# Stick-breaking decoder step on 8 cores: the V phase of the first decode pair interleaved with the K phase of the second

## The chip, the cores and the metric

One Trainium2 chip, all 8 cores. Each core runs the same program on its own prompt of 2048 tokens and its own 4 of the 32 decode sequences; the cores exchange nothing. The metric is the device time of the slowest core in microseconds.

## The reference, cut to what matters

One layer: RMSNorm, one projection into q, k, v, convolution inputs and gates, stick-breaking attention beside a short gated convolution, a merge, an output projection, a SwiGLU block, a final norm. Prompt and decode tokens go through the same layer. The attention is

```python
z = jnp.einsum('bqhd,bkhd->bhqk', q, k) * (HEAD_DIM ** -0.5) + bias
log_beta = jax.nn.log_sigmoid(z)
log_1m = jnp.where(mask, jax.nn.log_sigmoid(-z), 0.0)
suffix = lax.cumsum(log_1m, axis=3, reverse=True) - log_1m
w = jnp.where(mask, jnp.exp(log_beta + suffix), 0.0)
return jnp.einsum('bhqk,bkhd->bqhd', w, v)
# decode: keys and values are read from a paged cache first
k_past = cache_k[l][page_table].reshape(n_dec, -1, SB_HEADS, HEAD_DIM)
v_past = cache_v[l][page_table].reshape(n_dec, -1, SB_HEADS, HEAD_DIM)
```

A decode sequence has 64 pages of 128 tokens, 8 heads of 64. Its cached keys are 16 MB in float32 and its values as much, so a core reads 134 MB of cache for its 4 sequences.

## The kernel before, in words

All instructions are emitted in one order by Python; each engine keeps its own share of that order as an in-order queue, and waits on semaphores where a tile that it reads or overwrites was last used by another engine or by a DMA. Dependencies are kept per buffer object. The stages are P1 (norm and transpose of x), P2 (projections and convolution), P3 (attention), P4 (gates, merge, output projection) and P5 (SwiGLU, final norm), with a barrier before P3, P4 and P5. The text calls P3 stage 3, P4 stage 4 and P5 stage 5.

**Stage 3, the prompt's attention.** The list `pairs` has 352 entries: 8 heads, 4 query groups c of 512 columns, and for each 4c+4 key blocks of 128 tokens and one of 16 (the meta tokens). Three of each group are narrower (128, 256 or 384 columns). The last loop of the stage runs over s from 0 to 353; one pass is called slot s here. It emits `S1(s)` (logits on TensorE, an exponential and a logarithm on ScalarE), `S2(s-1)` (two matmuls with triangular and all-ones matrices, an addition on VectorE, an exponential on ScalarE, and a copy of the running sum that alternates between ScalarE and VectorE), `S3(s-2)` (weights times values on TensorE), and then one call of `pd_step()`. At the group's last block the 64x512 result is copied out by ScalarE.

**Stage 3, the decode.** `pd_gen()` is a generator that emits the decode attention in small pieces; `pd_step()` asks it for the next piece once a slot. If the last piece returned "K", every third slot is skipped; after any other value no slot is. After the loop the generator is run to its end. A core's 4 sequences are handled as two pairs (`pr`), each with the 128 page rows of two sequences on the 128 partitions. For each pair:

- The query is broadcast to all partitions by a matmul into PSUM bank 7 (`PD_BANK`) and copied by ScalarE to `qb_t`.
- K phase, 64 chunks of two tokens per page (`TK` = 2, `NCH` = 64): `gather` (line 606) fetches a 128x1024 float32 chunk of cache_k by an indirect DMA issued on GpSimd, GpSimd multiplies it with the query (`tt`, line 298), and VectorE sums it over the head dimension (`k_reduce`, line 622) into `z_t`. Three chunk buffers `kch`, gathers issued two chunks ahead. The reduction of chunk ch-1 is emitted ahead of the multiplication of chunk ch. One chunk per step, "K" returned.
- Two steps between: exponential and logarithm on ScalarE, eight scans on VectorE (line 643), a small matmul into `PD_BANK`, additions, an exponential and two casts into the weights `wz`. These steps return None.
- V phase, 64 chunks: `gather` fetches a chunk of cache_v into bfloat16 buffers `vch` (three of them), TensorE multiplies 16 weight columns with 512 value columns twice (line 288, the form 128*16 128x512) and accumulates over all 128 tokens in `PD_BANK`. Each gather overwrites the buffer that the matmuls of three chunks earlier read. "V" returned.
- A copy of the result, four transposes (line 670), another copy and eight small copies into `oT`. Returns None.

Before the first pair, 128 small operations on VectorE (line 303) compute the gather indices. In slots the order is: slot 0 the indices; K phase of pair 0 in slots 1 to 96; slots 97 and 98; V phase in 99 to 162; slot 163; K phase of pair 1 in 164 to 258; slots 259 and 260; V phase in 261 to 324; slot 325; no decode from 326 on.

Helpers own most lines of the profile: matmul 288, transpose 292, activation 295, tensor_tensor 298, copy 310 (ScalarE) and 311 (VectorE), gather 606. All SBUF tiles are called arena, all PSUM banks pb.

Of the kernel before, what the change touches and what calls it, by code (L numbers as in the profile page):

```python
# [9 lines left out]
AF = mybir.ActivationFunctionType  # L10
ALU = mybir.AluOpType
AX = mybir.AxisListType
# [171 lines left out]
def build_program(phases=ALL_PHASES, cache_rows=NPHYS * 64):  # L184
    nc = bass.Bass("TRN2", target_bir_lowering=False)
    S = Sched()
# [9 lines left out]
    ck_in = din("cache_k", [cache_rows, 1024])  # L196
    cv_in = din("cache_v", [cache_rows, 1024])
# [31 lines left out]
    with es:  # L229
# [57 lines left out]
        def mm(out, lhsT, rhs, start, stop, r=(), w=(), skip=False):  # L287
            return S.emit("pe", lambda e: e.matmul(out, lhsT, rhs, start=start, stop=stop, skip_group_check=skip),  # L288
                          reads=r, writes=w)
# [4 lines left out]
        def act(out, in_, func, r=(), w=(), **kw):  # L294
            return S.emit("act", lambda e: e.activation(out, in_, func, **kw), reads=r, writes=w)  # L295

        def tt(eng, out, in0, in1, op, r=(), w=()):
            return S.emit(eng, lambda e: e.tensor_tensor(out, in0, in1, op), reads=r, writes=w)  # L298
# [6 lines left out]
        def stt(out, in0, scalar, in1, op0, op1, r=(), w=()):  # L305
            return S.emit("dve", lambda e: e.scalar_tensor_tensor(out, in0, scalar, in1, op0, op1), reads=r, writes=w)  # L306

        def cpy(eng, out, in_, r=(), w=()):
            if eng == "act":
                return S.emit("act", lambda e: e.copy(out, in_), reads=r, writes=w)  # L310
            return S.emit(eng, lambda e: e.tensor_copy(out, in_), reads=r, writes=w)  # L311
# [5 lines left out]
        ident_f = CONST.take([128, 128])  # L317
# [8 lines left out]
        sbb = CONST.take([128, 8])  # L326
        cw = CONST.take([128, 12])
        sel_f = CONST.take([NM + ND, 256])
        ustr_f = CONST.take([128, 128])
# [26 lines left out]
        b = Buf()  # L356
# [25 lines left out]
        oT = TAIL.take([128, 4, 2052], BF16)  # L382
        hTb = [Buf() for _ in range(5)]
        ycTb = [Buf() for _ in range(5)]
        oTb = [Buf() for _ in range(5)]
# [17 lines left out]
        for i in range(NT + 1):  # L403
            k = i % 2
# [97 lines left out]
        for nsub in range(4):  # L502
            for (c0, n, ci) in CH:
                pb, pbb = feat_mm(2, nsub, c0, n, hTb[ci])
                S.emit("act", (lambda o, i_: (lambda e: e.mul(o, i_, 0.125)))(qT[:, nsub, c0:c0 + n], pb[:, 0:n]),
                       reads=[pbb], writes=[qTb[ci]])
# [10 lines left out]
        for nsub in range(4):  # L517
# [7 lines left out]
            for (c0, n, ci) in [(2048, NM + ND, 4)] + CH:  # L525
                k = rr["n"] % 2
# [5 lines left out]
                if ci == 4:  # L532
                    tt("dve", u[:, 2:2 + NM], pxc[:, 0:NM], cgt[k][:, 0:NM], ALU.mult, r=[pxcb, cgtb[k]], w=[ub])
                    tt("dve", udec[:, nsub, :], pxc[:, NM:NM + ND], cgt[k][:, NM:NM + ND], ALU.mult,
                       r=[pxcb, cgtb[k]], w=[udecb])
# [5 lines left out]
                       r=[pbgb, cvtb[k]], w=[ycTb[4]])  # L541
# [21 lines left out]
        P3 = Reg(p3_start, big_end)  # L563
# [11 lines left out]
        TK = 2  # L575
        NCH = 128 // TK
        GA = Reg(GEN.start, GEN.end)
        z_t = GA.take([128, 8, 128])
        e2_t = GA.take([128, 8, 128])
        s2_t = GA.take([128, 8, 128])  # L580
        pf_t = GA.take([128, 8, 128])
        zb, e2b, s2b, pfb = Buf(), Buf(), Buf(), Buf()
        kch = [P3.take([128, TK * 512]) for _ in range(3)]
        kchb = [Buf(), Buf(), Buf()]
        vch = [P3.take([128, TK * 512], BF16) for _ in range(3)]
        vchb = [Buf(), Buf(), Buf()]
        idxa = P3.take([128, 2, NCH], I32)
        idxb = Buf()
        qb_t = P3.take([128, 512])
        qbb = Buf()  # L590
        w2_t = P3.take([128, 8, 128])
        w2b = Buf()
        wz = P3.take([128, 128, 16], BF16)
        wzb = Buf()
        tot_t = P3.take([128, 16])
        totb = Buf()
        od_t = P3.take([16, 512])
        odb = Buf()
# [6 lines left out]
        def gather(out, off, src, ob):  # L605
            return S.emit("pool", lambda e: e.indirect_dma_start(  # L606
                out=out, out_offset=None, in_=src,
                in_offset=bass.IndirectOffsetOnAxis(ap=off, axis=0)), reads=[idxb], writes=[ob], dma=True)

        def pd_gen():  # L610
            for pr in range(2):
                for ch in range(NCH):
                    ts("dve", idxa[:, pr, ch:ch + 1], ptab[:, pr:pr + 1], float(NCH), float(ch), ALU.mult, ALU.add, w=[idxb])
            mset("dve", ones_f, 1.0, w=[onesb])
            mset("pool", wz, 0.0, w=[wzb])
            yield
            for pr in range(2):
                mm(PD_BANK, sel_f[:, pr * 128:(pr + 1) * 128], qtok, True, True, r=[qtokb], w=[PD_BANKb])
                cpy("act", qb_t, PD_BANK, r=[PD_BANKb], w=[qbb])
                def k_reduce(ch_):  # L620
                    kk = ch_ % 3
                    S.emit("dve", (lambda o, i_: (lambda e: e.tensor_reduce(o, i_, AX.X, ALU.add)))(  # L622
                        z_t[:, :, ch_ * TK:(ch_ + 1) * TK].rearrange("p h t -> p t h"),
                        kch[kk].rearrange("p (t h d) -> p t h d", t=TK, h=8)), reads=[kchb[kk]], writes=[zb])

                gather(kch[0], idxa[:, pr, 0:1], ck_in, kchb[0])
                gather(kch[1], idxa[:, pr, 1:2], ck_in, kchb[1])
                for ch in range(NCH):
                    k = ch % 3
                    if ch >= 1:  # L630
                        k_reduce(ch - 1)
                    k3 = kch[k].rearrange("p (t n) -> p t n", t=TK)
                    tt("pool", k3, k3, qb_t.unsqueeze(1).broadcast_to([128, TK, 512]), ALU.mult,
                       r=[kchb[k], qbb], w=[kchb[k]])
                    if ch + 2 < NCH:
                        gather(kch[(ch + 2) % 3], idxa[:, pr, ch + 2:ch + 3], ck_in, kchb[(ch + 2) % 3])
                    yield "K"
                k_reduce(NCH - 1)
                stt(z_t, z_t, 0.125, sbb.unsqueeze(2).broadcast_to([128, 8, 128]), ALU.mult, ALU.add, r=[zb], w=[zb])
                act(e2_t, z_t, AF.Exp, r=[zb], w=[e2b])  # L640
                act(s2_t, e2_t, AF.Ln, r=[e2b], w=[s2b], bias=1.0)
                for h in range(8):
                    S.emit("dve", (lambda o, d0, d1: (lambda e: e.tensor_tensor_scan(o, d0, d1, 0.0, ALU.mult, ALU.add)))(
                        pf_t[:, h, :], ones_f, s2_t[:, h, :]), reads=[s2b, onesb], writes=[pfb])
                cpy("dve", tot_t[:, 0:8], pf_t[:, :, 127], r=[pfb], w=[totb])
                yield
                mm(PD_BANK[:, 0:8], ustr_f, tot_t[:, 0:8], True, True, r=[totb], w=[PD_BANKb])
                tt("dve", tot_t[:, 8:16], tot_t[:, 0:8], PD_BANK[:, 0:8], ALU.add, r=[totb, PD_BANKb], w=[totb])
                tt("dve", w2_t, pf_t, s2_t, ALU.subtract, r=[pfb, s2b], w=[w2b])
                tt("dve", w2_t, w2_t, z_t, ALU.add, r=[w2b, zb], w=[w2b])  # L650
                tt("dve", w2_t, w2_t, tot_t[:, 8:16].unsqueeze(2).broadcast_to([128, 8, 128]), ALU.subtract,
                   r=[w2b, totb], w=[w2b])
                act(e2_t, w2_t, AF.Exp, r=[w2b], w=[e2b])
                cpy("dve", wz[0:64, :, 0:8], e2_t[0:64].rearrange("p h t -> p t h"), r=[e2b], w=[wzb])
                cpy("dve", wz[64:128, :, 8:16], e2_t[64:128].rearrange("p h t -> p t h"), r=[e2b], w=[wzb])
                yield
                gather(vch[0], idxa[:, pr, 0:1], cv_in, vchb[0])
                gather(vch[1], idxa[:, pr, 1:2], cv_in, vchb[1])
                for ch in range(NCH):
                    k = ch % 3  # L660
                    for t in range(TK):
                        tok = ch * TK + t
                        mm(PD_BANK[0:16, :], wz[:, tok, :], vch[k][:, t * 512:(t + 1) * 512], tok == 0, tok == 127,
                           r=[wzb, vchb[k]], w=[PD_BANKb])
                    if ch + 2 < NCH:
                        gather(vch[(ch + 2) % 3], idxa[:, pr, ch + 2:ch + 3], cv_in, vchb[(ch + 2) % 3])
                    yield "V"
                cpy("act", od_t, PD_BANK[0:16, :], r=[PD_BANKb], w=[odb])
                for hq in range(4):
                    S.emit("pe", (lambda o, i_: (lambda e: e.transpose(o, i_, ident_f[0:16, 0:16])))(  # L670
                        PD_BANK[:, hq * 16:(hq + 1) * 16], od_t[:, hq * 128:(hq + 1) * 128]), reads=[odb], writes=[PD_BANKb])
                cpy("act", odT.rearrange("p a b -> p (a b)"), PD_BANK[:, 0:64], r=[PD_BANKb], w=[odTb])
                for h in range(8):
                    hq, hp = h // 2, h % 2
                    src = odT[hp * 64:(hp + 1) * 64, hq, h:h + 9:8]
                    cpy("dve", oT[hp * 64:(hp + 1) * 64, hq, 2048 + 2 * pr:2048 + 2 * pr + 2], src,
                        r=[odTb], w=[oTb[4]])
                yield

        pdg = pd_gen() if run_pd else iter(())  # L680

# [361 lines left out]
```

How the kernel before makes its waits and increments, by code:

```python
        def replay(ename, handle):  # L140
# [13 lines left out]
                        val = d.semval  # L154
                    if key not in waits or waits[key][1] < val:
                        waits[key] = (sem, val)
                if ins.is_dma and ins.dval > 16:
                    key = ("d", ins.eng, ins.didx % DMA_K[ins.eng])
                    val = ins.dval - 16
                    if key not in waits or waits[key][1] < val:
                        waits[key] = (ins.dsem, val)
                for key, (sem, val) in waits.items():
                    if waited.get(key, 0) < val:
                        handle.wait_ge(sem, val)
                        waited[key] = val
                r = ins.fn(handle)
                if ins.is_dma:
                    r.then_inc(ins.dsem, 16)
                elif ins.needs_inc:
                    r.then_inc(sems[ename], 1)
            if ename in dcnt:
                K = DMA_K[ename]
                n = dcnt[ename]
                for k in range(min(K, n)):
                    uses = (n - 1 - k) // K + 1
                    handle.wait_ge(dsems[ename][k], 16 * uses)
```

## Time and profile before

| what | us |
|---|---|
| median of 3 timed runs (lowest, highest) | 2172.98 (2172.81, 2186.11) |
| the profiled execution's own time | 2171.19 |
| its span, core 0 (the slowest) | 2169.6 |
| busy: PE, DVE, ACT, POOL | 1676.4, 804.4, 928.0, 674.4 |
| spans of the 8 cores | 2150.2 to 2169.6 |
| mean granted TensorE clock of the cores | 0.783 to 0.790 |

PE is TensorE's matmuls, PEld its weight loads, DVE is VectorE, ACT ScalarE, POOL GpSimd. A clock of 1.00 is 2.4 GHz, 0.50 is 1.2 GHz. All rows below are of core 0. In waits, "A <- B" is the idle time of A that B's end closed. Stage 3 lies between some 369 and 1245 us.

### The profile page before, as it was taken

How to read it: one execution, taken by the hardware profiler on the slowest of the kernel's cores; microseconds unless marked ns; L12 is line 12 of the kernel's file. 1: busy time of each engine (PE TensorE's matmuls, PEld its weight loads, DVE VectorE, ACT ScalarE, POOL GpSimd, SP SyncE). 2: the span in 40 equal slices, each digit the busy share in tenths (PEclk: the TensorE clock that was granted, in tenths of full speed). 3: DMA queues.
4: the chain of work that ended last, by engine and by line, in shares of the span. 5: the costliest groups of instructions: out<-in, count | busy, mean ns of one | idle time of the engine just before them, and what ended most of it. 6: DMA issues, size and time to landing. Idle time of an engine off the chain costs nothing.

```text
span 2169.6 us, 24518 instructions; the slowest of 8 cores (2150.2 to 2169.6 us)
## 1 busy us (share of the span) xinstructions
PE 1676.4 (77%) x6868; PEld 612.6 (28%) x6868; DVE 804.4 (37%) x1382; ACT 928.0 (43%) x1702; POOL 674.4 (31%) x514
## 2 busy tenths in 40 slices
PE   1598961788868888876878838989616999679998
PEld 0243420111112111111222113334313444334443
DVE  2310441677754356766343402222231222332222
ACT  2332101788868778887787801111021111221111
POOL 0000220999934369996342011111011110001000
PEclk9999985555569855555796559999857999889999
DMA  8225000444448744443775092112278652325601
GB/s 151 80 115 96 6 1 11 145 152 149 146 79 118 107 118 152 146 146 102 107 116 74 1 151 72 40 58 78 69 158 104 76 75 64 117 34 65 78 30 50
DMA packets 127239, 197.17 MB, mean 91 GB/s; under 512 B 15520, under 2 KB 78772, under 8 KB 127108
## 3 DMA queue, kind: packets, MB, share of 16 engines
q0 software_dynamic: 102288, 144.30, 35.4%
q1 hardware_dynamic: 24820, 51.30, 6.9%
q8 instruction: 61, 1.00, 0.2%
q14 instruction: 70, 0.57, 0.1%
HBM read 247.45 MB, written 25.30 MB: 126 GB/s over the span
## 4 chain that ended last, share of the span: by engine, by line
PE 51%; DMA 20%; POOL 15%; issue 6%; DVE 5%; ACT 2%; SPq 1%; DVEq 0%; ACTq 0%; POOLq 0%
PE pb L288 50%; POOL arena L298 12%; DMA arena<-cache_v,arena 7%; DMA arena<-x 4%; POOL arena L606 3%; DMA arena<-w_in 2%; DMA cs<-arena 2%; DMA arena<-w_down 2%; DVE arena L298 2%; ACT arena L295 2%; DMA arena<-cache_k,arena 1%; PE pb L292 1%; DMA arena<-w_gate 1%; DVE arena L302 1%; ACT arena L310 1%
## 5 line engine op out<-in xcount | busy, mean ns | idle before, releaser
L288 PE MATMUL pb<-arena 128*128 128x512 bf16 (+9 forms) x6588 | 1642.5, 389 | 345.9 <-ACT arena L310 60.8
L288 PEld LDWEIGHTS pb<-arena 128*128 128x128 bf16 (+4 forms) x6588 | 586.3, 101 | 1400.3 <-issue 922.1
L298 DVE TENSOR_TENSOR arena<-pb,arena 128x512 f32<-128x512 f32 (+7 forms) x656 | 425.3, 653 | 999.6 <-PE pb L288 666.0
L295 ACT ACTIVATE arena<-arena 128x512 bf16<-128x512 f32 (+7 forms) x780 | 473.5, 628 | 350.9 <-DVE arena L298 219.6
L298 POOL TENSOR_TENSOR arena<-arena 128x1024 f32<-128x1024 f32 (+2 forms) x168 | 344.2, 2049 | 246.7 <-DVE arena L298 197.7
L295 ACT ACTIVATE arena<-pb 128x512 f32<-128x512 f32 (+1 forms) x190 | 97.4, 513 | 484.0 <-PE pb L288 482.6
L295 ACT ACTIVATE arena<-pb,arena 128x512 f32<-128x512 f32 (+5 forms) x384 | 231.0, 602 | 43.7 <-PE pb L288 40.9
L622 DVE TENSOR_REDUCE arena<-arena 128x16 f32<-128x1024 f32 x128 | 155.9, 1218 | 87.4 <-POOL arena L298 87.3
L606 POOL DMA_INDIRECT arena<-cache_v,arena x128 | 120.3, 940 | 204.7 <-PE pb L288 199.1
L310 ACT COPY arena<-pb 128x512 f32<-128x512 f32 (+6 forms) x221 | 113.3, 514 | 135.7 <-PE pb L288 100.9
L292 PE MATMUL pb<-arena 128*128 128x128 bf16 (+2 forms) x272 | 33.1, 298 | 137.2 <-DVE arena L302 94.9
L285 POOL DMA_DIRECT2D arena<-w_gate x22 | 19.3, 879 | 376.3 <-PE pb L288 376.3
L606 POOL DMA_INDIRECT arena<-cache_k,arena x128 | 125.8, 983 | 28.9 <-POOL arena L298 17.6
L311 DVE COPY arena<-pb 128x512 f32<-128x512 f32 (+3 forms) x160 | 94.6, 591 | 6.4 <-PE pb L288 4.5
L295 ACT ACT_TABLE_LOAD x8 | 10.3, 1283 | 178.7 <-PE pb L288 159.9
L285 POOL DMA_DIRECT2D arena<-w_in x10 | 8.8, 883 | 227.5 <-PE pb L288 186.6
L292 PEld LDWEIGHTS pb<-arena 128*128 128x128 bf16 (+2 forms) x272 | 25.4, 135 | 145.4 <-issue 145.4
L306 DVE SCALAR_TENSOR_TENSOR arena<-arena 128x512 f32<-128x512 f32 (+3 forms) x59 | 50.2, 851 | 35.3 <-POOL arena L302 24.3
L302 POOL TENSOR_SCALAR arena<-arena 128x512 f32<-128x512 f32 x16 | 25.0, 1565 | 72.6 <-DVE arena L298 72.6
L311 DVE CAST arena<-pb 128x512 bf16<-128x512 f32 (+1 forms) x17 | 11.7, 691 | 78.9 <-ACT arena L310 78.9
L310 ACT CAST arena<-pb 64x512 bf16<-64x512 f32 (+2 forms) x52 | 28.1, 549 | 26.5 <-PE pb L288 26.2
L303 DVE TENSOR_SCALAR arena<-arena 128x1 int32<-128x1 int32 x128 | 7.9, 145 | 57.6 <-DMA cs<-arena 57.4
(26 smaller groups left out, 135.0 us busy)
## 6 DMA issues: line engine op xcount, KB each, us to landing
arena<-x SPq DMA_DIRECT2D x32, 512.0 KB, 4.1
arena<-w_gate POOLq DMA_DIRECT2D x22, 512.0 KB
arena<-w_up POOLq DMA_DIRECT2D x22, 512.0 KB
arena<-w_in POOLq DMA_DIRECT2D x10, 1024.0 KB
x1s<-arena SPq DMA_DIRECT2D x16, 512.0 KB, 2.9
arena<-x1s SPq DMA_DIRECT2D x16, 512.0 KB, 8.8
y<-arena SPq DMA_DIRECT2D x16, 512.0 KB, 2.6
arena<-w_down POOLq DMA_DIRECT2D x4, 1408.0 KB
```

Of the source, the lines that this page charges most:

```text
L285: return S.emit(q, lambda e: e.dma_start(out=out, in_=in_, **kw), reads=r, writes=w, dma=True)
L288: return S.emit("pe", lambda e: e.matmul(out, lhsT, rhs, start=start, stop=stop, skip_group_check=skip), reads=r, writes=w)
L292: return S.emit("pe", lambda e: e.transpose(out, in_, ident), reads=r, writes=w)
L295: return S.emit("act", lambda e: e.activation(out, in_, func, **kw), reads=r, writes=w)
L298: return S.emit(eng, lambda e: e.tensor_tensor(out, in0, in1, op), reads=r, writes=w)
L302: return S.emit(eng, lambda e: e.tensor_scalar(out, in0, s1, None, op0), reads=r, writes=w)
L303: return S.emit(eng, lambda e: e.tensor_scalar(out, in0, s1, s2, op0, op1), reads=r, writes=w)
L306: return S.emit("dve", lambda e: e.scalar_tensor_tensor(out, in0, scalar, in1, op0, op1), reads=r, writes=w)
L310: return S.emit("act", lambda e: e.copy(out, in_), reads=r, writes=w)
L311: return S.emit(eng, lambda e: e.tensor_copy(out, in_), reads=r, writes=w)
L606: return S.emit("pool", lambda e: e.indirect_dma_start(out=out, out_offset=None, in_=src, in_offset=bass.IndirectOffsetOnAxis(ap=off, axis ...
L622: S.emit("dve", (lambda o, i_: (lambda e: e.tensor_reduce(o, i_, AX.X, ALU.add)))(z_t[:, :, ch_ * TK:(ch_ + 1) * TK].rearrange("p h t -> p ...
```

## The change

`pd_gen` is taken apart into `Kph`, `MID`, `Vph` and `FIN` with the same instructions, each pair's query has a tile of its own (`qb_t1`), both broadcasts are emitted in the first step, and the steps of `Vph(0)` and `Kph(1)` are taken together, one of each per step, with "K" returned while the K side is not done. The K gathers of pair 1 and the V gathers of pair 0 go through the same queue (POOL) and keep their own three buffers each. The other helper functions, `pd_step` and the attention loop stay as they are.

```diff
+        qb_t1 = P3.take([128, 512])
+        qbs = [qb_t, qb_t1]
+        qbbs = [qbb, Buf()]
+
+        def Kph(pr):
+            gather(kch[0], idxa[:, pr, 0:1], ck_in, kchb[0])
+            gather(kch[1], idxa[:, pr, 1:2], ck_in, kchb[1])
+            for ch in range(NCH):
+                k = ch % 3
+                if ch >= 1:
+                    k_reduce(ch - 1)
+                k3 = kch[k].rearrange("p (t n) -> p t n", t=TK)
+                tt("pool", k3, k3, qbs[pr].unsqueeze(1).broadcast_to([128, TK, 512]), ALU.mult,
+                   r=[kchb[k], qbbs[pr]], w=[kchb[k]])
+                if ch + 2 < NCH:
+                    gather(kch[(ch + 2) % 3], idxa[:, pr, ch + 2:ch + 3], ck_in, kchb[(ch + 2) % 3])
+                yield "K"
+            k_reduce(NCH - 1)
+
+        def MID(pr):
...
+            yield "M"
...
+            yield "M"
+
+        def Vph(pr):
+            gather(vch[0], idxa[:, pr, 0:1], cv_in, vchb[0])
+            gather(vch[1], idxa[:, pr, 1:2], cv_in, vchb[1])
+            for ch in range(NCH):
+                k = ch % 3
+                for t in range(TK):
+                    tok = ch * TK + t
+                    mm(PD_BANK[0:16, :], wz[:, tok, :], vch[k][:, t * 512:(t + 1) * 512], tok == 0, tok == 127,
+                       r=[wzb, vchb[k]], w=[PD_BANKb])
+                if ch + 2 < NCH:
+                    gather(vch[(ch + 2) % 3], idxa[:, pr, ch + 2:ch + 3], cv_in, vchb[(ch + 2) % 3])
+                yield "V"
+
         def pd_gen():
...
             mset("pool", wz, 0.0, w=[wzb])
-            yield
             for pr in range(2):
                 mm(PD_BANK, sel_f[:, pr * 128:(pr + 1) * 128], qtok, True, True, r=[qtokb], w=[PD_BANKb])
-                cpy("act", qb_t, PD_BANK, r=[PD_BANKb], w=[qbb])
...
+                cpy("act", qbs[pr], PD_BANK, r=[PD_BANKb], w=[qbbs[pr]])
+            yield "K"
+            yield from Kph(0)
+            yield from MID(0)
+            gv, gk = Vph(0), Kph(1)
+            while True:
+                a_ = next(gv, "done")
+                b_ = next(gk, "done")
+                if a_ == "done" and b_ == "done":
+                    break
+                yield "K" if b_ != "done" else "V"
+            FIN(0)
+            yield "M"
+            yield from MID(1)
+            yield from Vph(1)
+            FIN(1)
+            yield "M"
```

## Rows read from the trace of the kernel before

**Rows 1.** Page, part 4: chain that ended last, by engine, then by line.

```profile
PE 51%; DMA 20%; POOL 15%; issue 6%; DVE 5%; ACT 2%; SPq 1%; DVEq 0%; ACTq 0%; POOLq 0%
PE pb L288 50%; POOL arena L298 12%; DMA arena<-cache_v,arena 7%; DMA arena<-x 4%; POOL arena L606 3%; DMA arena<-w_in 2%; DMA cs<-arena 2%; DMA arena<-w_down 2%; DVE arena L298 2%; ACT arena L295 2%; DMA arena<-cache_k,arena 1%; PE pb L292 1%; DMA arena<-w_gate 1%; DVE arena L302 1%; ACT arena L310 1%
```

**Rows 2.** Windows of stage 3; columns: length, busy us (instructions) per engine, PEclk, DMA share, GB/s.

```profile
376.20:602.70 226.50, 184.94 (x418) 41.51 (x418) 156.01 (x222) 185.06 (x338) 211.22 (x127) 0.50 0.46 149
602.70:624.20 21.50, 7.72 (x17) 1.83 (x15) 14.62 (x22) 9.88 (x15) 5.21 (x4) 0.50 0.25 37
624.20:775.30 151.10, 124.42 (x403) 30.73 (x403) 56.55 (x104) 122.99 (x225) 59.18 (x63) 0.86 0.75 114
775.30:786.30 11.00, 9.09 (x19) 2.04 (x17) 4.00 (x12) 8.14 (x15) 2.29 (x1) 0.50 0.00 1
786.30:1008.60 222.30, 183.80 (x404) 40.40 (x405) 155.51 (x215) 184.09 (x330) 208.00 (x126) 0.50 0.46 147
1008.60:1029.00 20.40, 7.96 (x17) 1.84 (x16) 14.74 (x22) 9.91 (x15) 4.56 (x4) 0.50 0.25 39
1029.00:1180.00 151.00, 127.56 (x408) 31.44 (x407) 55.31 (x104) 121.44 (x226) 57.29 (x61) 0.83 0.74 107
1180.00:1186.70 6.70, 4.49 (x13) 1.19 (x11) 3.32 (x12) 4.78 (x9) 0.00 (x0) 0.50 0.00 1
1186.70:1239.40 52.70, 49.05 (x100) 10.07 (x101) 23.94 (x38) 49.46 (x85) 0.00 (x0) 0.50 0.00 1
1202.70:1212.00 9.30, 8.41 (x24) 2.48 (x25) 4.57 (x10) 8.19 (x18) 0.00 (x0) 0.50 0.00 0
```

**Rows 3.** Timeline of POOL, first K phase: start, us, instruction, idle before.

```profile
383.01 0.98 POOL L606 DMA_INDIRECT arena<-cache_k,arena  x1 [0.15 <-issue]
384.01 2.35 POOL L298 TENSOR_TENSOR arena<-arena 128x1024 f32<-128x1024 f32 x1
386.52 0.98 POOL L606 DMA_INDIRECT arena<-cache_k,arena  x1 [0.16 <-POOL arena L298]
```

**Rows 4.** Groups of POOL in the first K phase, 376.2 to 602.7.

```profile
L298 POOL TENSOR_TENSOR arena<-arena 128x1024 f32<-128x1024 f32 x63 | 148.7, 2360 | 4.5 <-DMA arena<-cache_k,arena 3.0 <-DVE arena L622 0.2
L606 POOL DMA_INDIRECT arena<-cache_k,arena x64 | 63.0, 984 | 17.5 <-POOL arena L298 9.0 <-DVE arena L314 7.5 <-DVE arena L298 0.5
```

**Rows 5.** Waits in the first K phase: total us, times, longest.

```profile
DVE arena L622 <- POOL arena L298: 44.5, 44, 4.0
```

**Rows 6.** Waits, then V matmuls, of the first V phase, 624.2 to 775.3.

```profile
POOL arena L606 <- PE pb L288: 101.6, 61, 16.9
...
PE pb L288 <- DMA arena<-cache_v,arena: 20.0, 32, 1.7
...
L288 PE MATMUL pb<-arena 128*16 128x512 bf16 x126 | 43.6, 432 | 20.9 <-DMA arena<-cache_v,arena 20.0 <-issue 0.7
```

**Rows 7.** Pieces of the chain around the first V phase: start, us, what.

```profile
598.62 4.36 DMA arena<-cache_k,arena
...
767.07 6.42 DMA arena<-cache_v,arena
```

**Rows 8.** Timeline of POOL, end of the first K phase.

```profile
605.61 0.98 POOL L606 DMA_INDIRECT arena<-cache_v,arena  x1
606.90 0.94 POOL L606 DMA_INDIRECT arena<-cache_v,arena  x1 [0.30 <-issue]
608.14 0.94 POOL L606 DMA_INDIRECT arena<-cache_v,arena  x1 [0.30 <-issue]
```

**Rows 9.** Timeline of POOL, start of the second K phase.

```profile
784.01 2.35 POOL L298 TENSOR_TENSOR arena<-arena 128x1024 f32<-128x1024 f32 x1 [13.50 <-ACT arena L310]
```

**Rows 10.** Timeline of DVE, start of stage 3.

```profile
367.11 7.78 DVE L303 TENSOR_SCALAR arena<-arena 128x1 int32<-128x1 int32 x127 [0.24 <-issue]
```

**Rows 11.** Groups in the slots without decode, 1186.7 to 1239.4.

```profile
L288 PE MATMUL pb<-arena 128*128 128x512 bf16 x40 | 22.4, 607 | 3.2 <-ACT arena L310 2.9 <-DVE arena L311 0.3
...
L295 ACT ACTIVATE arena<-pb,arena 128x512 f32<-128x512 f32 (+5 forms) x25 | 16.2, 646 | 0.1
```

More of the change, by code:

```diff
@@ L608, in gather, with k_reduce @@
                 in_offset=bass.IndirectOffsetOnAxis(ap=off, axis=0)), reads=[idxb], writes=[ob], dma=True)
+        qb_t1 = P3.take([128, 512])
+        qbs = [qb_t, qb_t1]
+        qbbs = [qbb, Buf()]
+        def k_reduce(ch_):
+            kk = ch_ % 3
+            S.emit("dve", (lambda o, i_: (lambda e: e.tensor_reduce(o, i_, AX.X, ALU.add)))(
+                z_t[:, :, ch_ * TK:(ch_ + 1) * TK].rearrange("p h t -> p t h"),
+                kch[kk].rearrange("p (t h d) -> p t h d", t=TK, h=8)), reads=[kchb[kk]], writes=[zb])
@@ new lines, in MID @@
+        def MID(pr):
+            stt(z_t, z_t, 0.125, sbb.unsqueeze(2).broadcast_to([128, 8, 128]), ALU.mult, ALU.add, r=[zb], w=[zb])
+            act(e2_t, z_t, AF.Exp, r=[zb], w=[e2b])
+            act(s2_t, e2_t, AF.Ln, r=[e2b], w=[s2b], bias=1.0)
+            for h in range(8):
+                S.emit("dve", (lambda o, d0, d1: (lambda e: e.tensor_tensor_scan(o, d0, d1, 0.0, ALU.mult, ALU.add)))(
+                    pf_t[:, h, :], ones_f, s2_t[:, h, :]), reads=[s2b, onesb], writes=[pfb])
+            cpy("dve", tot_t[:, 0:8], pf_t[:, :, 127], r=[pfb], w=[totb])
+            yield "M"
+            mm(PD_BANK[:, 0:8], ustr_f, tot_t[:, 0:8], True, True, r=[totb], w=[PD_BANKb])
+            tt("dve", tot_t[:, 8:16], tot_t[:, 0:8], PD_BANK[:, 0:8], ALU.add, r=[totb, PD_BANKb], w=[totb])
+            tt("dve", w2_t, pf_t, s2_t, ALU.subtract, r=[pfb, s2b], w=[w2b])
+            tt("dve", w2_t, w2_t, z_t, ALU.add, r=[w2b, zb], w=[w2b])
+            tt("dve", w2_t, w2_t, tot_t[:, 8:16].unsqueeze(2).broadcast_to([128, 8, 128]), ALU.subtract,
+               r=[w2b, totb], w=[w2b])
+            act(e2_t, w2_t, AF.Exp, r=[w2b], w=[e2b])
+            cpy("dve", wz[0:64, :, 0:8], e2_t[0:64].rearrange("p h t -> p t h"), r=[e2b], w=[wzb])
+            cpy("dve", wz[64:128, :, 8:16], e2_t[64:128].rearrange("p h t -> p t h"), r=[e2b], w=[wzb])
+            yield "M"
@@ new lines, in FIN @@
+        def FIN(pr):
+            cpy("act", od_t, PD_BANK[0:16, :], r=[PD_BANKb], w=[odb])
+            for hq in range(4):
+                S.emit("pe", (lambda o, i_: (lambda e: e.transpose(o, i_, ident_f[0:16, 0:16])))(
+                    PD_BANK[:, hq * 16:(hq + 1) * 16], od_t[:, hq * 128:(hq + 1) * 128]), reads=[odb], writes=[PD_BANKb])
+            cpy("act", odT.rearrange("p a b -> p (a b)"), PD_BANK[:, 0:64], r=[PD_BANKb], w=[odTb])
+            for h in range(8):
+                hq, hp = h // 2, h % 2
+                src = odT[hp * 64:(hp + 1) * 64, hq, h:h + 9:8]
+                cpy("dve", oT[hp * 64:(hp + 1) * 64, hq, 2048 + 2 * pr:2048 + 2 * pr + 2], src,
+                    r=[odTb], w=[oTb[4]])
@@ L615, in pd_gen @@
             mset("pool", wz, 0.0, w=[wzb])
-            yield
             for pr in range(2):
                 mm(PD_BANK, sel_f[:, pr * 128:(pr + 1) * 128], qtok, True, True, r=[qtokb], w=[PD_BANKb])
-                cpy("act", qb_t, PD_BANK, r=[PD_BANKb], w=[qbb])
[L620 to L678, printed above, removed]
```

## Prediction

> **What bounds the kernel now.** The profiled execution took 2171.2 us, of which core 0 spans 2169.6; the median of the three timed runs is 2173.0, so 1.8 us are added to a sum made on the trace. A measurement of this kernel can tell about 1% (22 us) from no change.
>
> I read the chain that ended last first [rows 1]: TensorE carries half of it, but the next largest piece is GpSimd's multiplication (12%), then the gather of cache_v (7%). Both lie in stage 3, so I cut stage 3 into windows at the starts of its slots (the first exponential of slot s on ScalarE) [rows 2]. By the generator's own rule the first K phase fills slots 1 to 96, the first V phase 99 to 162, the second K phase 164 to 258, the second V phase 261 to 324, and slots 327 to 353 carry attention alone. Decode thus ends some 26 slots before attention does: what sets stage 3 is the sum of all slots, each at the rate of its own limit, not the length of the decode chain.
>
> Rates from rows 2: K0, slots 2 to 97, 226.5 us / 95 = 2.38 us a slot, K1 222.3 / 93 = 2.39, clock 0.50. There POOL is busy 211.2 of 226.5 us and GpSimd repeats a fixed pattern [rows 3, 4]: a multiplication of 2.36 us, a gap of 0.16, a gather of 0.98, a gap of 0.02: 3.51 us a chunk, which at two chunks in three slots is 2.35 us a slot. VectorE waits for it in the reduction (44.5 us, [rows 5]). This phase is bound by GpSimd.
>
> V0, slots 100 to 163, takes 151.1 / 63 = 2.40 us a slot, at a mean clock of 0.86. GpSimd is idle for 101.6 us waiting for TensorE [rows 6] and only some 38% busy; TensorE waits 20 us for landings of up to 6.4 us [rows 6, 7]. The slots without decode, 327 to 351, take 52.7 / 24 = 2.20 us (24 first exponentials and one of another kind are the 25 of [rows 11]), with ScalarE 49.5 us busy and at clock 0.50 [rows 2]. So a whole V chunk beside attention costs only 0.2 to 0.3 us more than attention alone: the V phase is already nearly hidden, and the engine that it leaves idle is exactly the one that bounds the K phase.
>
> **The change, part by part.** The new order is: K0 in slots 1 to 96 as before; MID(0) as before; then 64 steps that each carry a V chunk of pair 0 and a K chunk of pair 1. Such a step returns "K", so they are throttled to two in three slots and fill slots 99 to 193. Then FIN(0) and MID(1) (195 to 197), the V phase of pair 1 (198 to 261), FIN(1), and free slots from 264 on: 87 up to slot 351, where there were 24.
>
> (1) A merged step on GpSimd. Its queue runs V gather, multiplication, K gather. All are in the trace: 2.36 + 0.16 + 0.98 as before, then a gap of 0.30 before a gather that follows another, and 0.94 for the V gather [rows 8], then 0.02: 4.76 us. Without the gap between gathers, 4.46; with no gap at all 4.28 (lower end). I take 4.76, since both gathers shown behind another one have the 0.30. The chunk-0 multiplication and its gathers run during MID(0), since nothing there waits for TensorE. From about 627 us 62 periods follow (295 us); the last two steps lack both gathers (-4.4). Slots 100 to 194 then take about 294 us, or 3.13 us a slot.
>
> Does something else bind a merged pair of steps and its three slots (9.5 us)? TensorE: 3 x 184.9/95 = 5.8 us of attention at half clock plus two chunks, each two matmuls at 0.43 us in V0 [rows 6] and at most 0.61 at half clock [rows 11], = 7.6 to 8.3. ScalarE: 3 x 1.95 = 5.8. VectorE: 3 x 156/95 = 4.9, reductions included. DMA: a K chunk takes 0.46 x 3.51 = 1.6 us of the 16 engines, a V chunk 0.75 x 2.40 = 1.8 [rows 2], together 3.4 of 4.76, a share of 0.72, no higher than V0's 0.75. A K gather has some 7 us until its multiplication; landings took 4.4 for K and up to 6.4 for V [rows 7]. All have room. So the attention slots in this phase wait for VectorE, which waits for GpSimd in the reduction.
>
> (2) The added wait: V gather ch+2 overwrites the buffer that the matmuls of ch-1 read, so GpSimd now waits for TensorE in the phase that it bounds, and the multiplication is queued behind it. The lower end is 0. The nearest row is V0, 101.6 us over 61 gathers = 1.67 us each [rows 6], the upper end. I take 0: matmuls ch-1 are issued ahead of the reduction of ch-2, which is let go when multiplication ch-2 ends, while GpSimd reaches V gather ch+2 about 6.2 us after that (0.16 + 0.98 + 0.30 + 0.94 + 2.38 + 0.16 + 0.98 + 0.30), over two slots of attention's own pace.
>
> (3) Removed: K1 (93 slots, 222.3), V0 (63 slots, 151.1) and the three slots between them (11.0) [rows 2]: 384.4 us. In those three GpSimd idled 13.5 us before its first multiplication, behind the broadcast of q [rows 9]; that goes and is inside the 11.0. The second broadcast moves to slot 0, where the index arithmetic on VectorE (7.78 us, 127 instructions, [rows 10]) lies beside it and holds the first gather anyway: taken as 0. Its upper end is what those three slots cost over three free ones, 11.0 - 6.3 = 4.7 us; below 0 it can't go, since no work leaves slot 0. What is late next at the end of V0 is FIN(0), which now sits before MID(1).
>
> (4) Added: the merged phase, 94 slots, 294 us; two slots with FIN(0), 6.7 us as after V1 [rows 2]; and 63 more slots of attention alone. Their pace: five slots around a change of column group take 9.3 us (1.87 each) [rows 2], the other 19 of the 24 take 43.4 (2.28). A head has 20 of the first kind and 24 of the second: 92.1 / 44 = 2.09. The 63 take 132 us. Ends: 1.87 and 2.28, -14 and +12 us. The clock was 0.50 in the free slots before, and I expect it to be so again.
>
> (5) Unchanged: both MIDs (21.5 and 20.4), the V phase of pair 1 (151.0), the end of it (6.7), and stages 4 and 5, which start behind a barrier. GpSimd's weight loads for stage 4 wait for that barrier, so its earlier idleness buys nothing.
>
> Sum: 294 + 6.7 + 132 - 384.4 = +48 us. Stage 3 ends near 1292 us instead of 1244, the span is about 2218, the profiled run about 2219, and the median 2221 us.
>
> In one sentence: 64 V gathers of 1.24 us each are moved from an idle GpSimd to a fully busy one (+79 us at most), and the slots that they leave save only 0.3 us each.
>
> **A rule weighed.** A gather's issue holds GpSimd 0.94 to 0.98 us [rows 3, 8], with the next multiplication only after it. The Trainium skill's page "DMA: Bandwidth & Descriptors", section "Anatomy of one DMA — SWDGE (gpsimd) path", calls descriptor generation small, its cost only showing after many descriptors. By that, V gathers would be almost free beside the multiplication, which is rival C's mechanism. The trace of these 128-row gathers does not agree.
>
> **Rivals.** A: the forecast. B: the added wait is real. If TensorE reaches matmuls ch-1 later than 6.2 us after multiplication ch-2 ends, GpSimd, VectorE and TensorE wait in a ring. For it: V0's 1.67 us a gather. Against: there the wait is TensorE's pace with GpSimd otherwise empty. Price: 63 x (4.46 + 1.67 - 4.76) = +86 us on top, at half of it +43: 2264 to 2307 us.
>
> C, the other side, faster: the V gather's time on GpSimd disappears behind the multiplication and the merged step stays at 3.51 us. Its place is the merged phase; it saves 63 x (294/63 - 3.51) = 73 us against A, giving -25: 2148 us. It decides once a merged step takes under 294/63 - 48/63 = 3.9 us, that is, a V gather under some 0.4 us. Against it: no gather in 128 K chunks overlaps a multiplication.
>
> D: A's terms all at their low end (period 4.28: -24; free slot 1.87: -14): +10, 2183 us, within 1%.
>
> E, that the throttle doesn't apply to merged steps: each returns "K" while the K side lives, so it applies; if it did not, 64 slots would still take about 300 us, and 32 more free slots would be added (+67). I give it no weight of its own beyond B's.
>
> **How the numbers follow.** A 0.76, B 0.12, C 0.04, D 0.08. Forecast 2221. The range leaves out C, D and the worse half of B with a little of A: low 2196 (period about 4.4 with free slots near 2.0), high 2264 (period about 5.2 with free slots at 2.28, or half of B). Faster by over 1%: C, 0.04. Within 1%: D, 0.08. Slower by over 1%: A and B, 0.88.
>
> **What would show it.** Right: in the merged window POOL busy about nine tenths with a period near 4.7 us; VectorE's reduction waiting for GpSimd more per chunk than now; clock 0.50 and 160 to 170 GB/s; slots of 3.1 us; a POOL row that is empty for the last 180 us of stage 3 at 2.1 us a slot; stages 4 and 5 as long as before. GpSimd waiting for TensorE in total near the second V phase's 97 us and little in the merged window. Wrong: a period under 4 us (C); long waits of the gathers for TensorE in the merged window (B); free slots well off 2.1 us; a difference outside stage 3.

## The result, and the profile after

| | before | changed |
|---|---|---|
| median of ten timed runs, us | 2172.9 | 2213.8 |
| ratio, 95% interval | | 1.0187 [1.0161, 1.0214] |
| the pair timed once more on another chip, ratio | | 1.0225 [1.0203, 1.0247] |
| the profiled execution: slowest core's span, us | 2169.6 | 2212.2 |
| stage 3, mean of 8 cores (index arithmetic to the first weight load of stage 4), us | 878.0 | 924.7 |
| stages 4 and 5, mean of 8 cores, us | 918.7 | 911.0 |

Ratios leave out the runs in which one die was held at a lower clock. The kernel became 1.9% slower, 41 us, and 2.3% or 49 us on the second chip. The forecast was slower by 48 us.

The windows of stage 3 of the changed kernel, cut at the same kind of slot starts as [rows 2] and on the same core 0 (span 2204.9 us; the slowest core of this run is core 4). Columns as there: length, busy us (instructions) of PE, PEld, DVE, ACT, POOL, then PEclk, DMA share, GB/s.

```profile
378.60:606.30 227.70, 185.41 (x418) 41.65 (x419) 156.37 (x222) 184.90 (x338) 211.43 (x127) 0.50 0.46 148
606.30:630.20 23.90, 7.80 (x17) 1.83 (x15) 16.61 (x22) 9.80 (x16) 11.37 (x8) 0.50 0.42 100
630.20:924.10 293.90, 224.06 (x539) 45.63 (x539) 156.11 (x217) 188.36 (x335) 264.45 (x184) 0.58 0.71 163
924.10:930.50 6.40, 4.62 (x13) 1.30 (x12) 4.06 (x6) 5.06 (x9) 4.46 (x4) 0.50 0.20 44
930.50:950.10 19.60, 8.07 (x17) 1.85 (x16) 14.75 (x29) 9.53 (x13) 0.76 (x1) 0.50 0.21 35
950.10:1100.20 150.10, 124.13 (x399) 30.69 (x398) 57.28 (x102) 124.35 (x224) 57.49 (x61) 0.88 0.75 107
1100.20:1107.00 6.80, 4.26 (x15) 1.28 (x14) 3.31 (x11) 5.04 (x11) 0.00 (x0) 0.74 0.00 0
1107.00:1288.80 181.80, 169.14 (x379) 37.24 (x379) 81.00 (x143) 169.52 (x309) 0.00 (x0) 0.50 0.00 1
```

The lines are slots 2 to 97 (K phase of pair 0), 97 to 100 (MID), 100 to 194 (merged), 194 to 196, 196 to 199 (MID), 199 to 262 (V phase of pair 1), 262 to 264, and 264 to 351 without decode. The third line is the change: 94 slots in 293.9 us, 3.13 us each, GpSimd busy for 264.5 of it (90%). The last is 87 slots in which GpSimd has no work, 2.09 us each: 24 were there before, and 63 are what the V slots of pair 0 turned into.

GpSimd's timeline inside the merged phase (start, us, instruction, idle before), to be held against [rows 3, 8]:

```profile
700.82 0.98 POOL L606 DMA_INDIRECT arena<-cache_k,arena  x1 [0.16 <-issue]
702.11 0.95 POOL L606 DMA_INDIRECT arena<-cache_v,arena  x1 [0.30 <-issue]
703.05 2.38 POOL L298 TENSOR_TENSOR arena<-arena 128x1024 f32<-128x1024 f32 x1
705.59 0.98 POOL L606 DMA_INDIRECT arena<-cache_k,arena  x1 [0.16 <-issue]
706.88 0.95 POOL L606 DMA_INDIRECT arena<-cache_v,arena  x1 [0.30 <-DMA arena<-cache_k,arena]
```

The 0.30 us before a V gather are put down now to issue, now to a DMA or to VectorE, but they are the same 0.30 us as between two gathers that waited for nothing [rows 8]: the gap is read by its size, not by the name behind it. Over the whole merged window, GpSimd's groups and then, in a second fence, the waits that matter:

```profile
L298 POOL TENSOR_TENSOR arena<-arena 128x1024 f32<-128x1024 f32 x62 | 146.9, 2369 | 0.5
L606 POOL DMA_INDIRECT arena<-cache_k,arena x61 | 59.8, 980 | 10.0 <-issue 7.0 <-DMA arena<-cache_k,arena 2.4 <-PE pb L288 0.6
L606 POOL DMA_INDIRECT arena<-cache_v,arena x61 | 57.8, 947 | 24.5 <-DVE arena L616 10.4 <-issue 7.6 <-PE pb L288 6.3
```

```profile
DVE arena L616 <- POOL arena L298: 109.4, 52, 3.1
...
PE pb L288 <- DMA arena<-cache_v,arena: 18.1, 18, 2.5
...
POOL arena L606 <- PE pb L288: 6.8, 3, 6.3
```

From one K gather to the next it is 705.59 - 700.82 = 4.77 us: multiplication, 0.16, K gather, 0.30, V gather, with no idle time that isn't the same gap each time. VectorE's reduction (L616 now) waits 109.4 us for the multiplication, where it was 44.5 in the K phase before [rows 5]. The gathers wait 6.8 us for TensorE. Of these 6.3 are one wait that ends as the phase begins, for the matmuls of the first chunk, which wait for the weights `wz`. In the V phase before it was 101.6 us [rows 6].

### The profile page after: what moved, and what is told of

It reads as the page before. It is cut to its first block, busy times and chain, and to the rows that moved or that the text cites. A ratio compares the mean times of both kernels' runs of the same rounds, so it can differ in the third digit from the quotient of the medians.

```text
span 2212.2 us, 24397 instructions; the slowest of 8 cores (2188.5 to 2212.2 us)
## 1 busy us (share of the span) xinstructions
PE 1679.2 (76%) x6748; PEld 612.8 (28%) x6868; DVE 809.0 (37%) x1382; ACT 929.2 (42%) x1702; POOL 676.3 (31%) x514
## 4 chain that ended last, share of the span: by engine, by line
PE 52%; DMA 16%; POOL 12%; DVE 8%; issue 6%; ACT 4%; SPq 1%; DVEq 0%; ACTq 0%; POOLq 0%
PE pb L288 51%; POOL arena L298 10%; DMA arena<-cache_v,arena 4%; DMA arena<-x 4%; DVE arena L298 3%; DVE arena L616 3%; ACT arena L295 2%; DMA cs<-arena 2%; DMA arena<-w_in 2%; POOL arena L606 2%; DMA arena<-w_down 2%; ACT arena L310 2%; PE pb L292 1%; DVE arena L302 1%; DMA arena<-w_gate 1%
## 5 line engine op out<-in xcount | busy, mean ns | idle before, releaser
L295 ACT ACTIVATE arena<-arena 128x512 bf16<-128x512 f32 (+6 forms) x780 | 474.8, 628 | 377.8 <-DVE arena L298 245.8
L616 DVE TENSOR_REDUCE arena<-arena 128x16 f32<-128x1024 f32 x128 | 156.1, 1220 | 155.2 <-POOL arena L298 154.3
L310 ACT COPY arena<-pb 128x512 f32<-128x512 f32 (+3 forms) x221 | 113.3, 513 | 135.1 <-PE pb L288 106.0
```

## The experiments

The theory: a V gather costs GpSimd 1.24 us, and the change moves 64 of them into a phase whose length is GpSimd's alone, out of one in which GpSimd stood idle; a GpSimd-bound phase has a fixed length, whatever number of attention slots lies beside it. Its rivals: a ring of waits through TensorE, the second stream of gathers, or the issue of a gather being cheap and the loss elsewhere. All windows below are of core 0.

**e1, the V gathers taken out of the merged phase** from chunk 3 on, 61 of 64 (the matmuls stay; they read old values, so the first pair's output is not computed).

```diff
-                if ch + 2 < NCH:
+                if ch + 2 < NCH and (pr == 1 or ch < 1):
                     gather(vch[(ch + 2) % 3], idxa[:, pr, ch + 2:ch + 3], cv_in, vchb[(ch + 2) % 3])
```

> The changed kernel without the V gathers of pair 0 from chunk 3 on; the matmuls stay and read old values, so this part of the decode output is left out. My theory (a V gather holds GpSimd 1.24 us in a phase that GpSimd bounds): the merged step falls from 4.76 to 3.51 us, slots 100 to 194 take 221 to 226 us instead of 294, clock 0.50, and the time is about 70 us under the changed kernel, near 2144 us. If the issue of a gather were cheap and the loss came from elsewhere (traffic, waits for TensorE): under 15 us saved. If TensorE at half clock became the next limit (8.2 us for three slots and two V chunks): the merged slots take 2.6 us or more, 245 us in all, and the time is near 2165 us.

The time was 2157.9 us in the one run, beside 2179.7 for the kernel before on that chip: 22 us under it, where the changed kernel is 41 to 49 over it on the two chips on which it ran. That is 14 us over the 2144 expected; the kernel before took 7 us more on this chip than on the first one. Slots 100 to 194, window of this kernel:

```profile
632.20:854.00 221.80, 183.08 (x530) 43.76 (x539) 154.45 (x216) 183.72 (x335) 203.41 (x122) 0.77 0.46 145
```

94 slots took 221.8 us instead of 293.9, 72 us or 1.18 us for each of the 61 gathers left out; stage 3 was 857.1 us on the mean of the cores, 68 under the changed kernel. The period is back at a K chunk's. What I had wrong is the clock: its mean was 0.77, not 0.50, so the third outcome (TensorE at half clock becoming the limit) was not put to the test. The rival that a gather's issue is cheap falls. This run alone can't tell a gather's issue from its traffic, since both went. The groups of the changed kernel above can: in the merged window GpSimd's idle time put down to landings of cache_k is 2.4 us, nearly all of it the usual gap, and its multiplication takes 2.37 us against 2.36 before.

**e2, a merged step in every second slot**, instead of two of three.

```diff
-                yield "K" if b_ != "done" else "V"
+                yield "KV" if b_ != "done" else "V"
...
+            if not force and pd_state["ph"] == "KV" and pd_state["n"] % 2 == 0:
+                return True
```

> The changed kernel with the merged steps in every second slot instead of two of three: 64 steps over slots 99 to 224. My theory (the merged phase lasts 64 periods of 4.76 us whatever attention does, so attention slots put beside it are free): slots 100 to 225 take 295 to 305 us, as long as 94 slots did, about 2.4 us a slot, and 31 slots of 2.1 us vanish from the tail: 55 to 62 us under the changed kernel, 2152 to 2159 us, which is also 14 to 21 us under the kernel before. Rival (interleaving itself slows attention to 3.1 us a slot through shared traffic or the ring of waits): the phase grows to over 350 us and nothing or little is saved, 2200 us or more.

**e6, a merged step in every slot.**

```diff
-                yield "K" if b_ != "done" else "V"
+                yield "V"
```

> The changed kernel with a merged step in every slot, the other direction from e2_half. My theory: the 63 slots 100 to 163 take 290 to 296 us, 4.65 us each, as long as 94 and 125 slots did; the tail gains 32 slots of 2.1 us; 67 us over the changed kernel, near 2285 us. Rival (the period depends on how much attention runs beside it): the phase gets shorter than 280 us, and the time lies under 2270 us.

The merged window of e2 (slots 100 to 225), then, in a second fence, that of e6 (slots 100 to 163) and its slots without decode (232 to 351):

```profile
627.60:923.70 296.10, 249.18 (x661) 56.63 (x671) 183.97 (x267) 246.25 (x444) 264.80 (x185) 0.69 0.71 163
```

```profile
623.80:917.50 293.70, 179.33 (x403) 33.00 (x403) 126.88 (x167) 130.49 (x225) 264.39 (x184) 0.51 0.69 164
1098.10:1348.60 250.50, 233.53 (x516) 50.86 (x517) 111.85 (x194) 234.42 (x422) 0.00 (x0) 0.50 0.00 1
```

These are the plainest lines of the study. With 63, 94 and 125 attention slots beside them, the 63 merged chunks take 293.7, 293.9 and 296.1 us, and POOL is busy 264.4, 264.5 and 264.8. The length belongs to GpSimd; up to 125 attention slots in it are free. e2 took 2159 and 2164 us, against 2174 to 2183 for the kernel before on that chip, and its stage 3 was 863.8 us against 878.0 before and 924.7 changed: 61 us less than the changed kernel by moving 31 slots. e6 took 2283.0 in its one run, its stage 3 992.5, 68 us more by 32 slots the other way. Both expectations hold to a few us.

**e3, the new code with V and K phase one after the other**, so that only the second query tile and the early broadcasts are left of the change.

```diff
                 a_ = next(gv, "done")
-                b_ = next(gk, "done")
-                if a_ == "done" and b_ == "done":
+                if a_ == "done":
                     break
-                yield "K" if b_ != "done" else "V"
+                yield "V"
             FIN(0)
             yield "M"
+            yield from gk
```

> The changed kernel's code with V phase and K phase in sequence again; what stays of the change is the second query tile and both broadcasts in slot 0. My theory (those parts are worth nothing or a little): slots 163 to 166 shrink from 11.0 to 7 to 9 us, the start grows by 0 to 3 us, the time lies within 5 us of the kernel before, 2168 to 2175 us. If the early broadcasts or the new tile were part of the loss, the time stays above 2185 us.

Measured 1.0006 [0.9981, 1.0030], stage 3 878.3 us against 878.0. The parts other than the interleaving are worth nothing that can be measured. A detail was missed: the three slots 163 to 166 did not shrink. GpSimd's timeline of e3 there:

```profile
775.67 2.35 POOL L298 TENSOR_TENSOR arena<-arena 128x1024 f32<-128x1024 f32 x1 [3.90 <-DMA arena<-cache_k,arena]
778.16 0.98 POOL L606 DMA_INDIRECT arena<-cache_k,arena  x1
779.16 2.36 POOL L298 TENSOR_TENSOR arena<-arena 128x1024 f32<-128x1024 f32 x1
786.90 0.97 POOL L606 DMA_INDIRECT arena<-cache_k,arena  x1 [5.38 <-DVE arena L616]
```

The first multiplication indeed starts earlier, after 3.9 us of waiting for its gather's landing instead of 13.5 behind the broadcast [rows 9], but the gain is handed back at 786.90, where GpSimd waits 5.4 us for a reduction that stands in VectorE's queue. The window is 11.0 us as before.

**e4, the kernel before with K steps in three of five slots.** If the theory holds, the same cure works without interleaving: the 26 slots left over at the end are spread over the two K phases.

```diff
-            if not force and pd_state["ph"] == "K" and pd_state["n"] % 3 == 0:
+            if not force and pd_state["ph"] == "K" and pd_state["n"] % 5 in (0, 3):
```

> The kernel before with K steps in three of five slots instead of two of three: each K phase covers 106 slots, decode ends in slot 347. My theory (a K phase lasts 64 periods of 3.51 us, 225 us, and attention slots beside it are free until it is attention that binds, at 2.1 us a slot): each K phase takes 225 to 240 us for 106 slots instead of 229 for 96, 20 or so free slots of 2.1 us vanish, and the time is 2130 to 2155 us. Rival (a slot that carries a K step costs 2.38 us by itself, through VectorE's reduction and TensorE at half clock): the K phases grow to 252 us each and nothing is gained, 2170 us or more.

0.9813 [0.9789, 0.9838], 2139.2 us: faster than before. Its first K phase (slots 2 to 108) and first V phase (111 to 174):

```profile
379.40:612.50 233.10, 201.61 (x458) 45.91 (x465) 165.88 (x239) 206.63 (x378) 213.25 (x128) 0.50 0.46 145
632.30:782.40 150.10, 121.38 (x392) 30.51 (x398) 57.17 (x102) 124.91 (x223) 59.14 (x63) 0.87 0.76 113
```

106 slots take 233.1 us where 95 took 226.5: 11 more slots for 6.6 us. At 2.20 us a slot the phase is close to, not quite at, attention's own 2.09; the reduction's wait for GpSimd fell from 44.5 to 18.9 us.

**e8 and e10, e4 with four V buffers**, run twice.

```diff
-        vch = [P3.take([128, TK * 512], BF16) for _ in range(3)]
+        vch = [P3.take([128, TK * 512], BF16) for _ in range(4)]
...
+                gather(vch[2], idxa[:, pr, 2:3], cv_in, vchb[2])
...
-                    k = ch % 3
+                    k = ch % 4
...
-                    if ch + 2 < NCH:
-                        gather(vch[(ch + 2) % 3], idxa[:, pr, ch + 2:ch + 3], cv_in, vchb[(ch + 2) % 3])
+                    if ch + 3 < NCH:
+                        gather(vch[(ch + 3) % 4], idxa[:, pr, ch + 3:ch + 4], cv_in, vchb[(ch + 3) % 4])
```

> e4_k3of5 with four buffers for V and gathers three chunks ahead. If the V phase's 0.3 us a slot over free slots is the landing time of a gather (5 to 6 us for three slots), V slots go from 2.38 to 2.1 to 2.25 us, and the time falls by 15 to 30 us under e4_k3of5. If it is TensorE's two more matmuls or the 16 engines' bandwidth (share 0.75), V slots stay at 2.35 to 2.4 us and nothing moves.

> The kernel of e8_four_v_buffers again, on the same chip as e9_spread_four, as its partner: V slots of 2.07 to 2.10 us, K slots of 2.18 to 2.21 us, a ratio of 0.964 to 0.969 to the kernel before.

0.9662 [0.9641, 0.9683] and 0.9660 [0.9635, 0.9686], 2095.5 and 2100.3 us. The first V phase of e8, slots 111 to 174, then, in a second fence, TensorE's waits for landings in this phase, of e4 and of e8:

```profile
628.30:759.00 130.70, 111.36 (x399) 29.63 (x397) 57.22 (x102) 121.40 (x224) 58.07 (x62) 0.98 0.83 129
```

```profile
PE pb L288 <- DMA arena<-cache_v,arena: 19.9, 33, 1.2
PE pb L288 <- DMA arena<-cache_v,arena: 0.3, 1, 0.3
```

63 V slots in 130.7 us, 2.07 each, down from 2.38: the phase lost 19.4 us, and TensorE's waits for landings 19.6. That puts the whole surcharge of the V phase down to the landing time of a gather against three buffers. The granted clock rose with it, from 0.87 to 0.98, and no run holds the one and moves the other. Neither the two further matmuls nor the DMA engines cost anything that can be seen at a share of 0.83. The gain was larger than expected: stage 3 is 801.6 us on the mean of the cores against 838.9 for e4, 37 us less where 15 to 30 had been named. In e10 the V slots took 2.11 and 2.12 us and the K slots 2.22 and 2.17, each 0.01 or 0.02 beyond what was expected.

**e7 and e9, the interleaved version with its slots spread**: K steps in three of five slots, merged steps in two of five; e9 has the four V buffers as well.

```diff
-                yield "K" if b_ != "done" else "V"
+                yield "KV" if b_ != "done" else "V"
...
-            if not force and pd_state["ph"] == "K" and pd_state["n"] % 3 == 0:
-                return True
+            if not force and pd_state["ph"] == "K" and pd_state["n"] % 5 in (0, 3):
+                return True
+            if not force and pd_state["ph"] == "KV" and pd_state["n"] % 5 not in (1, 4):
+                return True
```

> The changed kernel with K steps in three of five slots and merged steps in two of five, so that GpSimd's 4.76 us stand beside 2.5 slots of attention. My theory: no phase is then bound by GpSimd; the 158 merged slots take 2.1 to 2.25 us each (332 to 356 us), and the time is 2125 to 2145 us, as e4_k3of5 or a little better, since one V phase less pays its 0.3 us a slot. Rival (merging costs attention something of its own, the wait on TensorE or the second stream of gathers): merged slots at 2.4 us or more, 380 us, over 2160 us.

> e7_spread (interleaved) with the four V buffers of e8_four_v_buffers (sequential), beside a repeat of the latter: is interleaving worth anything once neither GpSimd's rate nor the landings bind a phase? My theory: no. Attention's own 2.1 us a slot binds nearly everywhere, each order pays two MIDs, and only one V phase gets faster here: the last V phase falls from 151 to 131 us, 158 merged slots stay at 2.2 to 2.25 us, and the time is 2102 to 2112 us, 5 to 15 us over the sequential one. Rival (the merged slots at 2.23 us were held up by V landings too): they fall to 2.1 us, 20 us more, and the interleaved version wins at 2085 to 2090 us.

e7: 0.9792 [0.9774, 0.9809], 2124.0 us, just below the expected span. e9: 0.9699 [0.9673, 0.9724], 2112.4 us against 2100.3 for e10 on the same chip, within the 5 to 15 us over it that the theory had (the four runs of each, 2106.1 to 2118.9 and 2097.4 to 2105.4 us, only just do not overlap; stage 3 is 814.4 against 802.0 us). The merged window (slots 111 to 269) of e7, then that of e9 with its V phase (274 to 337):

```profile
630.10:983.20 353.10, 309.17 (x816) 71.35 (x814) 213.39 (x321) 309.66 (x561) 267.04 (x185) 0.68 0.59 137
```

```profile
634.80:991.50 356.70, 313.13 (x802) 71.62 (x814) 214.03 (x321) 310.75 (x560) 269.41 (x187) 0.65 0.59 135
1015.90:1145.10 129.20, 107.36 (x396) 29.66 (x401) 56.75 (x102) 119.61 (x224) 56.23 (x60) 0.99 0.84 123
```

Merged slots take 2.23 and 2.26 us: the fourth buffer does nothing there, so the rival for e9 falls. So with its slots spread the interleaved version beats the kernel before. It is not told apart from the sequential e4 (0.9792 against 0.9813, on two chips, with intervals that overlap), and with four V buffers the sequential order is 12 us better. What holds merged slots at 2.23 instead of 2.09 was not tried.

**e5, the changed kernel once more**, for stages 4 and 5.

> The changed kernel itself, on the chip of these runs, to settle two sums. Stage 3 grew by 47 us in the first pair of profiles (mean of the cores) and stages 4 and 5 shrank by 7. If the shrinking belongs to the change (more free slots at half clock before stage 4), stages 4 and 5 are again 7 us shorter than those of the kernels with a short tail, near 900 us, and the time is 40 us over the kernel before. If it was only that execution (e1_no_v_gather has the same tail and took 908 us), they take 905 to 909 us and the difference is 45 to 50 us. Slots 100 to 194: 293 to 295 us either way.

Slots 100 to 194 took 293.0 us, stage 3 925.4 on the mean (924.7 the first time), and the change cost 49 us. The expectation counts stages 4 and 5 from their first matmul, this document from the first weight load, some 11 us earlier. By the expectation's count they took 904.6 us, where the first profile of the changed kernel had 900.0, the kernel before 907.6 and e1 908.1. With 45 to 50 us named for the difference this is the second outcome, that it was only that execution, with 904.6 just under its 905. By the document's count, over the executions profiled: before 918.7, changed 911.0 and 915.9, e1 919.3 (same tail), e6 916.5 (a longer tail), e2 916.3, e3 920.2, e4 914.2, e7 914.0, e8 918.9, e9 918.6, e10 914.1. They vary by some us between executions and do not follow the tail. The first profile's 7.7 us is thus no settled part of the change; whether the change moves these stages by a few us stays open.

## Why the prediction was right

The forecast was 2221 us, range 2196 to 2264, with 0.88 on slower by over 1%. Measured 2213.8 us. Its steps, on core 0:

| step | predicted, us | measured |
|---|---|---|
| (1) period of a merged step | 4.76 | 4.77 |
| (1) slots 100 to 194 | 294 | 293.9 |
| (2) GpSimd waits for TensorE there | 0 | 6.8, of which 6.3 end as the phase begins |
| (3) broadcasts moved to slot 0 | 0 (up to 4.7) | 0, e3: stage 3 878.3 against 878.0 |
| (4) slots 194 to 196 with FIN(0) | 6.7 | 6.4 |
| (4) 63 more slots without decode | 132 | 181.8 - 52.7 = 129.1 |
| (5) K phase of pair 0 | 226.5 | 227.7 |
| (5) MIDs | 21.5, 20.4 | 23.9, 19.6 |
| (5) V phase of pair 1 | 151.0 | 150.1 |
| stage 3 in all | +48 | +47.0 (mean of cores +46.7) |
| outside stage 3 | 0 | -7.7 in this profile, not repeatable |

The mechanism is shown, not only fitted: taking the V gathers out returns the phase to the K rate (e1), and changing the number of slots beside it does not change its length (e2, e6). That the sum comes out to 1 us is partly luck: the added free slots took 3 us less than predicted (2.05 us each; the 2.09 of all 87 includes the 24 old ones at 2.20), and the first K phase and the first MID, taken as unchanged, took 3.6 us more.

The sizes that were off are small. The first MID takes 2.4 us longer, since GpSimd now works beside it (11.37 us busy, second line of the windows, against 5.21 in [rows 2]). The trace shows where 2.0 of them are. MID has three additions on VectorE over 128x1024 elements, both inputs in SBUF. The second one, in the kernel before, then, in a second fence, in the changed one, with the multiplication on GpSimd beside it:

```profile
615.99 1.23 DVE L298 TENSOR_TENSOR arena<-arena 128x1024 f32<-128x1024 f32 x1
```

```profile
619.75 2.34 POOL L298 TENSOR_TENSOR arena<-arena 128x1024 f32<-128x1024 f32 x1 [4.08 <-DMA arena<-cache_k,arena]
619.93 3.24 DVE L298 TENSOR_TENSOR arena<-arena 128x1024 f32<-128x1024 f32 x1
```

The addition ends 1.08 us after the multiplication instead of running beside it. In the other runs of the interleaved order with three V buffers (e1, e2, e5, e6, e7) one of the three additions likewise takes 3.17 to 3.38 us; in e3, where GpSimd is idle there, none does.

The mean clock in the merged phase was 0.58, not the 0.50 that I named as a sign; TensorE is not what binds there. Of the 7 us between the forecast and the measured median, stage 3 accounts for about one; in the two profiled executions the rest lies in stages 4 and 5. On the second chip the change cost 49 us.

One sum in the prediction does not come out. Rival D takes 24 us off for a period of 4.28 us; 62 periods that are 0.48 us shorter give 30 us, and D 2177 us. It stays within 1% and outside the range. And 9.3 us over five slots is 1.86 each, not 1.87.

Rival B, the ring of waits, falls: three waits in the whole phase. C, cheap gathers, falls by the period and by e1. Each of these gathers of 128 rows held GpSimd 0.95 to 0.98 us plus a gap, and 61 of them were worth 72 us. The Trainium skill's page "DMA: Bandwidth & Descriptors", section "Anatomy of one DMA — SWDGE (gpsimd) path", calls descriptor generation small. By the measurement that does not hold for a queue that is the bottleneck. D was not needed. E was right in its size: stage 3 of e6, the unthrottled version, took 68 us more, where +67 had been worked out; in whole times e6 is 63 us over the changed kernel on the same chip.

One reading in the prediction was too generous. It called the V phase "already nearly hidden" and took its 0.3 us a slot as given. e8 shows that to be removable, 19 and 17 us in the two V phases beside e4. It was no term of the sum.

## What to carry to other kernels

Before two phases are interleaved, write down for each what engine sets its rate and how busy that engine is in the other: here the V phase used an idle GpSimd, and moving its gathers beside the K phase made the busiest engine busier. A phase bound by one in-order queue kept its length here (293.7 to 296.1 us), and the attention slots put beside it were free as long as their own sum at 2.09 us a slot stayed well below that length. Near that point they are not quite free: 11 more slots cost e4 6.6 us. So the cheap move is to spread the foreground slots over such phases until none are left over (one changed condition: 1.9% faster), and then to look at the next limit by itself (one more buffer: a further 1.5%). When a profile shows slots without background work at the end, count how many there are and what phase could have had them.

## What the runs showed of the hardware that was not expected

- TensorE's granted clock had a mean of 0.50 in K slots, of 0.77 when V matmuls ran beside the same GpSimd rate (e1, window above), and of 0.98 in V slots of 2.07 us (e8), where V slots of 2.40 us had 0.86 [rows 2]. Attention alone stayed at 0.50, at 2.09 us a slot. In slots of 2.07 us at 0.98 and of 2.09 us at 0.50 ScalarE is busy for 93% of the time, and TensorE for 85% and 93%. That fits ScalarE setting attention's pace at either clock, but no run tests it.
- A gather that follows another gather starts 0.30 us after it, one that follows the multiplication 0.16 us, and the multiplication follows a gather with 0.00 to 0.02 us. These gaps were the same in every kernel and make up a tenth of the merged period.
- The 16 DMA engines ran at a mean share of 0.83 in V slots (e8) while TensorE waited 0.3 us in all for landings; with three buffers and a share of 0.75 it was 20 us [rows 6].
- VectorE and GpSimd held each other up only in some pairs of instructions. An addition on VectorE with both inputs in SBUF took 3.17 to 3.38 us instead of 1.23 when it began while GpSimd's multiplication was running. In e5 the multiplication, begun during such an addition, took 3.04 us instead of 2.36, and a K gather issued during one took 1.78 to 1.79 instead of 0.98. VectorE's reductions, which read one 128x1024 tile, took 1.20 to 1.22 us in the kernels before and changed, though 120 and 62 of their 128 ran partly beside a multiplication.
